# First group of an encoder block: six load pieces, per-half records, other banks, an early activation table

## The chip, the cores and the metric

The kernel runs on all 8 cores of one Trainium2 chip. Each core computes its own 2048 of 16384 tokens, with no traffic between cores. A run's time is that of the slowest core, in microseconds on the device; the measure is the median of the runs.

The engines of a core are TensorE (PE: matmuls, with PEld for its weight loads), VectorE (DVE), ScalarE (ACT), GpSimd (POOL) and SyncE (SP). POOL and SP issue the DMAs, which run on 16 DMA engines.

## The reference

One encoder layer on x of shape (1, 16384, 1024). What matters here is its first part:

```python
p = jnp.einsum('bsd,dn->bsn', x, w_in[l])
b_a, c_a, h_a = p[:, :, OFF_BA:OFF_CA], p[:, :, OFF_CA:OFF_HA], p[:, :, OFF_HA:OFF_UB]   # 1536 columns each
...
a = b_a * _centred_depthwise_conv(c_a * h_a, conv_w[l])     # width-3 conv along the tokens
bb = _spatial_gate(jax.nn.gelu(u_b), jax.nn.gelu(v_b), v_norm_g[l], v_norm_b[l], w_s[l], b_s[l])
y_a = jnp.einsum('bsc,cd->bsd', a, w_pa[l])
y_b = jnp.einsum('bsc,cd->bsd', bb, w_pb[l])
mix = jnp.einsum('bsd,de->bse', g_a * y_a + g_b * y_b, w_o[l])
x = _layernorm(ALPHA * x + mix, ln1_g[l], ln1_b[l])
hid = jnp.square(jax.nn.relu(jnp.einsum('bsd,df->bsf', x, w_ff1[l])))
x = _layernorm(ALPHA * x + jnp.einsum('bsf,fd->bsd', hid, w_ff2[l]), ln2_g[l], ln2_b[l])
```

So a channel of mixer A is the product of three projections of x: the first two (C and H) are multiplied, convolved over three neighbouring tokens, and multiplied by the third factor, B.

## The kernel before

A core takes its 2048 tokens in two halves of `T` = 1024 (`st` = 0, 1). For each it runs stage A (`stage_A`: the products of mixer A, with the units of mixer B between them), then `stage_YZ`, `stage_O`, `stage_F1` and `stage_F2`. All matmuls are bf16, 128 x 128 weights by 512 columns, into one of eight PSUM banks. The input stands transposed in SBUF as `xT` (eight row-blocks of 128 features by 1024 tokens; its storage is `regR`).

Weights come as numbered blocks of up to 512 KB through a ring of 8 slots (`ring`). `issue(i)` loads block i into slot i % 8 by a DMA on POOL's queue, which also turns float32 into bf16, and `release(i)` issues block i + 8 once the users of block i are through. A group `g` of stage A has two channel tiles of 128 (`ca` = 2g, 2g + 1) and three blocks: 3g and 3g + 1 hold the C and H columns of the lower and the upper four row-blocks, 3g + 2 those of B. So blocks 0, 1, 2 serve the first group, 3, 4, 5 group 1, and 6, 7, 8 group 2.

Order is written by hand. Every engine has a list in program order; `OP`, `PEG` (a run of matmuls, one record) and `DMA` add waits from the records (`Buf`) of what is read and written. A record knows only whole tiles: a writer waits for all readers and writers before it.

For a channel tile the work is: C and H for token half 0, then for half 1 (`ch_out`: ACT copies C out of PSUM into the product tile `hc`, DVE multiplies H into it), the edge columns from the neighbouring tokens (`xhT`, 4 columns, `halo_out`), `conv` (ACT fills the two edge columns of `hc` and writes the middle product into `cv`, two steps of DVE add the others), and two groups of B, whose results DVE multiplies with `cv` into `a_sb` (`b_out`).

The start differs, since everything has to be loaded first. `prologue` issues `xT` in four pieces of two row-blocks (512 KB each in bf16), each followed by the piece of blocks 0 and 1 for the same rows (256 KB each), then block 2, the edge columns `xhT`, blocks 3 to 7, the big weight `bigW` and `wsTb`. PE does 10 warm-up matmuls on zeros. `first_group` then keeps eight accumulations open, one in each bank, and works through them piece by piece; with the last piece each accumulation gets its last two matmuls and pairs of banks are handed to `ch_out`. Then come the four groups of B in banks 6, 7, 5, 4, the first two with the edge matmuls woven in (banks 0, 1), the two convs, and at the end the four `b_out`. Blocks 8, 9 and 10 are issued by `release` from there.

## Time and profile before

| | us |
|---|---|
| median of 3 runs | 1176.18 (1176.17 to 1176.6) |
| the profiled execution | 1173.57 |
| its span on core 0, the slowest | 1172.0 (cores: 1167.1 to 1172.0) |
| PE busy in that span | 1131.5 (97%) |
| DVE, ACT, POOL busy | 520.5, 274.7, 137.2 |

PE is busy almost everywhere, so the time is PE's matmuls plus what PE waits for. Busy times of the other engines say little by themselves. The profile names a line of the code for each instruction, but all matmuls stand on one line (L260) and all DMA issues on another (L143), as helpers record them; so one goes by tile names (`ring`, `regR`, `xhTs`) and by time. Times count from the start of the span. "Time to landing" runs from the start of an issue to the moment the data has arrived.

### The profile page before, as it was taken

What the parts mean: (1) busy time and instruction counts of PE and PEld (TensorE: products, weight loads), DVE (VectorE), ACT (ScalarE), POOL (GpSimd) and SP (SyncE); (2) the same over time, 40 slices, a digit from 0 to 9 for tenths busy, and PEclk for the clock granted to TensorE, in tenths of its full rate; (3) what the DMA queues carried; (4) which work ended last, traced back from release to release, by engine and by line L of the source; (5) the groups of instructions that cost most, each with busy time, mean ns of one, the idle gap of its engine ahead of it and who ended that gap; (6) DMA issues with size and microseconds to landing.
All of it is one profiled execution on the core that took longest, in us unless ns stands there. A gap on an engine that the chain in (4) does not pass through costs nothing.

```text
span 1172.0 us, 15316 instructions; the slowest of 8 cores (1167.1 to 1172.0 us)
## 1 busy us (share of the span) xinstructions
PE 1131.5 (97%) x5483; PEld 522.2 (45%) x5594; DVE 520.5 (44%) x741; ACT 274.7 (23%) x416; POOL 137.2 (12%) x252
## 2 busy tenths in 40 slices
PE   6899999999999999999998999999999999999996
PEld 2454444444444444444443444444444444444442
DVE  0545465322248433502188545642222853342347
ACT  0224422211125333100011443221111353330000
POOL 3002200000011010100120121000000101000012
PEclk8999999999999999999999999999999999999998
DMA  9975785455552384664448438554434307544402
GB/s 134 178 130 104 142 135 118 61 81 81 90 91 38 65 133 72 109 118 80 72 86 179 95 94 171 104 82 76 61 66 78 63 0 115 87 84 76 72 37 108
DMA packets 29594, 110.36 MB, mean 94 GB/s; under 512 B 3536, under 2 KB 3536, under 8 KB 29008
## 3 DMA queue, kind: packets, MB, share of 16 engines
q0 software_dynamic: 23616, 88.36, 47.4%
q1 hardware_dynamic: 5904, 21.02, 5.6%
q8 instruction: 46, 0.75, 0.2%
q14 instruction: 28, 0.23, 0.1%
HBM read 189.33 MB, written 8.39 MB: 169 GB/s over the span
## 4 chain that ended last, share of the span: by engine, by line
PE 88%; issue 4%; DMA 4%; DVE 3%; ACT 1%; POOL 0%; DVEq 0%; ACTq 0%; POOLq 0%
PE ps L260 87%; DMA ring<-wblk 4%; DVE regQ L725 1%; ACT regP L729 1%; DVE regQ L802 0%; DVE regP L486 0%; PE ps L263 0%; DVE t L481 0%; POOL ring L143 0%; POOL regR L143 0%; DVE st L727 0%; ACT t L480 0%; DVE regQ L804 0%; DVE st L734 0%; DVEq L129 0%
## 5 line engine op out<-in xcount | busy, mean ns | idle before, releaser
L260 PE MATMUL ps<-regR,ring 128*128 128x512 bf16 x2880 | 658.4, 380 | 19.3 <-DMA ring<-wblk 10.1
L260 PEld LDWEIGHTS ps<-regR,ring 128*128 128x128 bf16 x2944 | 285.5, 98 | 357.4 <-issue 25.4
L260 PE MATMUL ps<-ring,regP 128*128 128x512 bf16 x1003 | 220.2, 379 | 1.1
L143 POOL DMA_DIRECT2D ring<-wblk x150 | 80.5, 541 | 777.8 <-PE ps L260 775.3
L260 PEld LDWEIGHTS ps<-ring,regP 128*128 128x128 bf16 x1024 | 100.2, 98 | 120.8
L260 PE MATMUL ps<-regP,ring 128*128 128x512 bf16 x626 | 147.2, 379 | 0.7
L774 DVE TENSOR_TENSOR regP<-t 128x512 bf16<-128x512 f32 x128 | 88.0, 692 | 124.8 <-ACT t L773 124.8
L773 ACT ACTIVATE t<-ps 128x512 f32<-128x512 f32 x128 | 75.9, 597 | 134.6 <-PE ps L260 129.0
L260 PEld LDWEIGHTS ps<-regP,ring 128*128 128x128 bf16 x640 | 62.6, 98 | 75.5 <-issue 0.5
L812 DVE SCALAR_TENSOR_TENSOR regQ<-regQ,ps 128x512 f32<-128x512 f32 x32 | 22.0, 688 | 132.8 <-PE ps L260 132.6
L480 ACT ACTIVATE t<-ps 128x512 f32<-128x512 f32 x48 | 28.6, 598 | 195.8 <-PE ps L260 159.0
L481 DVE TENSOR_TENSOR t<-ps,t 128x512 f32<-128x512 f32 x48 | 33.0, 690 | 83.0 <-PE ps L260 43.4
L692 DVE TENSOR_TENSOR t<-ps,t 128x512 f32<-128x512 f32 x32 | 22.1, 692 | 96.4 <-ACT t L688 96.4
L694 DVE TENSOR_TENSOR t<-ps,t 128x512 f32<-128x512 f32 x32 | 22.1, 692 | 87.8 <-ACT t L690 87.8
L260 PE MATMUL ps<-bigW,regR 128*128 128x512 bf16 x250 | 56.9, 379 | 0.3
L260 PE MATMUL ps<-bigW,regP 128*128 128x512 bf16 x250 | 56.7, 379 | 0.3
L688 ACT ACTIVATE t<-ps,colv 128x512 f32<-128x512 f32 x32 | 22.0, 687 | 110.4 <-PE ps L260 110.4
L690 ACT ACTIVATE t<-ps,colv 128x512 f32<-128x512 f32 x32 | 22.0, 687 | 88.2 <-PE ps L260 88.2
L469 DVE SCALAR_TENSOR_TENSOR t<-t,colv,t 128x1024 f32<-128x1024 f32 x24 | 30.7, 1281 | 23.7 <-ACT t L467 23.4
L405 DVE BATCH_NORM_STATS2 stat<-regQ 128x6 f32<-128x512 f32 x32 | 22.2, 693 | 40.0 <-ACT regQ L617 23.4
L641 ACT ACTIVATE t<-ps 128x512 f32<-128x512 f32 x32 | 19.1, 597 | 81.4 <-PE ps L260 81.4
L260 PEld LDWEIGHTS ps<-bigW,regR 128*128 128x128 bf16 x256 | 24.8, 98 | 29.9
(60 smaller groups left out, 584.5 us busy)
## 6 DMA issues: line engine op xcount, KB each, us to landing
ring<-wblk POOLq DMA_DIRECT2D x130, 512.0 KB, 7.5
bigW<-wbig POOLq DMA_DIRECT2D x4, 2048.0 KB, 22.8
regQ<-x SPq DMA_DIRECT2D x16, 512.0 KB, 4.9
y<-regQ SPq DMA_DIRECT2D x16, 512.0 KB, 3.2
ring<-wblk POOLq DMA_DIRECT2D x16, 384.0 KB, 10.0
regR<-xT POOLq DMA_DIRECT2D x8, 512.0 KB, 14.2
ring<-wblk POOLq DMA_DIRECT2D x4, 256.0 KB, 14.6
t<-ln1g SPq DMA_DIRECT2D x2, 512.0 KB, 9.6
```

The costliest lines, as they stand in the source:

```text
L143: self.items.append(lambda e, out=out, in_=in_, sem=sem: e.dma_start(out=out, in_=in_).then_inc(sem, 16))
L260: return lambda e: e.matmul(out, lhsT=l, rhs=r, start=st, stop=sp_)
L405: OP(dve, lambda e, ap=ap, i=i: e.bn_stats(out=stt_[:, i * 6:(i + 1) * 6], in_=ap), reads=srcbufs, writes=[sB])
L469: OP(dve, lambda e: e.scalar_tensor_tensor(out=cv.t[:, 0:1024], in0=hc.t[:, 0:1024], scalar=colv[:, CV_CW0 + ca:CV_CW0 + ca + 1], in1=cv.t ...
L480: OP(act, lambda e: e.activation(out=hc.t[:, o:o + 512], in_=ps[:, bc, :], func=AF.Copy), reads=[bankB[bc]], writes=[hc.B])
L481: OP(dve, lambda e: e.tensor_tensor(out=hc.t[:, o:o + 512], in0=ps[:, bh, :], in1=hc.t[:, o:o + 512], op=ALU.mult), reads=[bankB[bh], hc.B ...
L688: OP(act, lambda e, bga=bga, sga=sga, oc=oc: e.activation(out=sga.t[:, :], in_=ps[:, bga, :], func=AF.Sigmoid, bias=colv[:, CV_BGA + oc:CV ...
L690: OP(act, lambda e, bgb=bgb, sgb=sgb, oc=oc: e.activation(out=sgb.t[:, :], in_=ps[:, bgb, :], func=AF.Sigmoid, bias=colv[:, CV_BGB + oc:CV ...
L692: OP(dve, lambda e, bya=bya, sga=sga: e.tensor_tensor(out=sga.t[:, :], in0=ps[:, bya, :], in1=sga.t[:, :], op=ALU.mult), reads=[bankB[bya] ...
L694: OP(dve, lambda e, byb=byb, sgb=sgb: e.tensor_tensor(out=sgb.t[:, :], in0=ps[:, byb, :], in1=sgb.t[:, :], op=ALU.mult), reads=[bankB[byb] ...
L773: OP(act, lambda e, b=b, r=r: e.activation(out=r.t[:, :], in_=ps[:, b, :], func=AF.Relu), reads=[bankB[b]], writes=[r.B])
L774: OP(dve, lambda e, r=r, fc=fc, hs=hs: e.tensor_tensor(out=hid[:, fc, hs], in0=r.t[:, :], in1=r.t[:, :], op=ALU.mult), reads=[r.B], writes ...
```

## The change

Five things, all around the first group:

- `PIECES` cuts the eight row-blocks of the first loads into six pieces of 1, 1, 2, 2, 1, 1. For both `xT` and the C and H weights the host now lays each piece out contiguously (`wfirst`, and `xT` by pieces), and the weight piece is issued ahead of the `xT` piece. The second half's `xT` is loaded in the same six pieces. Block 2 is loaded in two halves, one for each channel tile (`wbfirst`, `load_b0`).
- The last piece is one row-block, so each accumulation gets one matmul after it instead of two.
- `parts` gives a product tile three records, one for each token half and one for the edge columns, and `ch_out` uses the half's own. `conv` makes the middle product first and fills the edge columns after it.
- The four groups of B take banks 0, 1, 6, 7; the edge matmuls go with the second and third of them, into banks 4 and 5. The first tile's conv and `b_out` stand ahead of the second tile's conv. The main loop starts at bank 2 instead of 0.
- ACT runs a small Copy right at the start (`junk2`).

```diff
+PIECES = ((0, 1), (1, 1), (2, 2), (4, 2), (6, 1), (7, 1))
...
         def load_xT(st, c):
             wr = [xTB[c]] + (x1bB if c == 0 else [])
-            DMA(pool, xT[:, 2 * c:2 * c + 2, :].rearrange("p k n -> p (k n)"), xT_d[st * 128:(st + 1) * 128, 2 * c * T:(2 * c + 2) * T], xT_sem[c], writes=wr)
+            k0, n = PIECES[c]
+            r0 = st * 1024 + k0 * 128
+            DMA(pool, xT[:, k0:k0 + n, :].rearrange("p k n -> p (k n)"), xT_d[r0:r0 + n * 128, :].rearrange("(p k) n -> p (k n)", k=n), xT_sem[c], writes=wr)
 
         def load_w0(c):
-            issued.add(c // 2)
-            o = (c % 2) * 1024
-            DMA(pool, ring[:, c // 2, o:o + 1024], wb_d[(c // 2) * 128:(c // 2 + 1) * 128, o:o + 1024], w0_sem[c], writes=[w0B[c]])
+            k0, n = PIECES[c]
+            o = (k0 % 4) * 512
+            DMA(pool, ring[:, k0 // 4, o:o + n * 512], w0_d[k0 * 128:(k0 + n) * 128, :].rearrange("(p k) n -> p (k n)", k=n), w0_sem[c], writes=[w0B[c]])
+
+        def load_b0(j):
+            DMA(pool, ring[:, 2, j * 1024:(j + 1) * 1024], wb0_d[j * 128:(j + 1) * 128, :], wb0_sem[j], writes=[wb0B[j]])
...
         def prologue():
-            for c in range(4):
+            issued.update((0, 1, 2))
+            for c in range(len(PIECES)):
+                load_w0(c)
                 load_xT(0, c)
-                load_w0(c)
             OP(dve, lambda e: e.memset(regP[:, 0:512], 0.0), writes=[warmB])
+            OP(act, lambda e: e.activation(out=junk2[:], in_=regP[:, 0:8], func=AF.Copy), reads=[warmB])
...
-            issue(2)
+            load_b0(0)
+            load_b0(1)
...
+        def parts(tmp):
+            tmp.H = []
+            for _ in range(3):
+                b = Buf()
+                b.w = dict(tmp.B.w)
+                b.r = dict(tmp.B.r)
+                tmp.H.append(b)
+            return tmp
+
         def conv(st, ca, hc, cv):
+            OP(act, lambda e: e.activation(out=cv.t[:, 0:1024], in_=hc.t[:, 1:1025], func=AF.Identity, scale=colv[:, CV_CW1 + ca:CV_CW1 + ca + 1]),
+               reads=[hc.H[0], hc.H[1], hc.B, colvB], writes=[cv.B])
             OP(act, lambda e: e.activation(out=hc.t[:, 0:1026:1025], in_=hx[:, ca, 2 * st:2 * st + 2], func=AF.Copy),
-               reads=[hxB], writes=[hc.B])
-            OP(act, lambda e: e.activation(out=cv.t[:, 0:1024], in_=hc.t[:, 1:1025], func=AF.Identity, scale=colv[:, CV_CW1 + ca:CV_CW1 + ca + 1]),
-               reads=[hc.B, colvB], writes=[cv.B])
+               reads=[hxB], writes=[hc.H[2]])
...
-            OP(act, lambda e: e.activation(out=hc.t[:, o:o + 512], in_=ps[:, bc, :], func=AF.Copy), reads=[bankB[bc]], writes=[hc.B])
+            OP(act, lambda e: e.activation(out=hc.t[:, o:o + 512], in_=ps[:, bc, :], func=AF.Copy), reads=[bankB[bc]], writes=[hc.H[half]])
             OP(dve, lambda e: e.tensor_tensor(out=hc.t[:, o:o + 512], in0=ps[:, bh, :], in1=hc.t[:, o:o + 512], op=ALU.mult),
-               reads=[bankB[bh], hc.B], writes=[hc.B])
+               reads=[bankB[bh], hc.H[half]], writes=[hc.H[half]])
...
-            for n, (j, half, bbk) in enumerate(((0, 0, 6), (0, 1, 7), (1, 0, 5), (1, 1, 4))):
+            WB = ring[:, 2, :].rearrange("p (j k n) -> p j k n", j=2, k=8)
+            plan_b = ((0, 0, 0, None), (0, 1, 1, 0), (1, 0, 6, 1), (1, 1, 7, None))
+            for j, half, bbk, hj in plan_b:
...
+                if hj is not None:
+                    halo_out(hj, 4 + hj)
+                    conv(0, hj, hcs[hj], cvs[hj])
+                if hj == 0:
+                    b_out(0, 0, 0, cvs[0])
+                    b_out(0, 1, 1, cvs[0])
...
-            cur[0] = 0
+            b_out(1, 0, 6, cvs[1])
+            b_out(1, 1, 7, cvs[1])
+            cur[0] = 2
```

What this does to the instructions shows in three places. First, POOL's list in the prologue, from the first load on (names are the SBUF tile and the tensor in HBM, sizes are partitions by elements). Before:

```order
L143 DMA regR<-xT 128x2048
L143 DMA ring<-wblk 128x1024
L143 DMA regR<-xT 128x2048
L143 DMA ring<-wblk 128x1024
L143 DMA regR<-xT 128x2048
L143 DMA ring<-wblk 128x1024
L143 DMA regR<-xT 128x2048
L143 DMA ring<-wblk 128x1024
L143 DMA ring<-wblk 128x2048
L143 DMA xhTs<-xhT 128x32
L143 DMA ring<-wblk 128x2048 x5
```

After, from the third pair of loads on (two pairs of 128x512 and 128x1024 stand ahead of it):

```order
L144 DMA ring<-wfirst 128x1024
L144 DMA regR<-xT 128x2048
L144 DMA ring<-wfirst 128x1024
L144 DMA regR<-xT 128x2048
L144 DMA ring<-wfirst 128x512
L144 DMA regR<-xT 128x1024
L144 DMA ring<-wfirst 128x512
L144 DMA regR<-xT 128x1024
L144 DMA ring<-wbfirst 128x1024 x2
L144 DMA xhTs<-xhT 128x32
L144 DMA ring<-wblk 128x2048 x5
```

Fourteen loads stand ahead of `xhT` where nine stood, with the same bytes.

Second, PE's list from the last pieces of the first group to its first group of B. The names in brackets are the semaphores that an instruction waits for (`w0_`, `xT` and `wb0_` those of the pieces, `slot2` that of block 2, `ld_xh` that of the edge columns). Before:

```order
L260 MATMUL ps<-regR,ring 128x512 [waits w0_2,xT2]
L260 MATMUL ps<-regR,ring 128x512 x15
L260 MATMUL ps<-regR,ring 128x512 [waits w0_3,xT3]
L260 MATMUL ps<-regR,ring 128x512 x15
L260 MATMUL ps<-regR,ring 128x512 [waits slot2,ld_xh,s_act]
L260 MATMUL ps<-xhTs,ring 128x4 x2
```

After:

```order
L263 MATMUL ps<-regR,ring 128x512 [waits w0_4,xT4]
L263 MATMUL ps<-regR,ring 128x512 x7
L263 MATMUL ps<-regR,ring 128x512 [waits w0_5,xT5]
L263 MATMUL ps<-regR,ring 128x512 x7
L263 MATMUL ps<-regR,ring 128x512 [waits wb0_0,s_act]
L263 MATMUL ps<-regR,ring 128x512 x7
L263 MATMUL ps<-regR,ring 128x512 [waits ld_xh,s_dve,s_act]
L263 MATMUL ps<-xhTs,ring 128x4 x2
```

The last two pieces now have 8 matmuls each, and the edge matmuls moved from the first group of B to the second.

Third, DVE's list behind the four products of the first group (`t_0`, `t_1` are the product tiles, `t_2`, `t_3` the conv tiles, `regP` holds `a_sb`). Before:

```order
L476 TENSOR_TENSOR hx<-ps,hx 128x4 [waits s_pe,s_act]
L469 SCALAR_TENSOR_TENSOR t_2<-t_0,colv,t_2 128x1024 [waits s_act,ld_cv]
L471 SCALAR_TENSOR_TENSOR t_2<-t_0,colv,t_2 128x1024 [waits s_dve]
L476 TENSOR_TENSOR hx<-ps,hx 128x4 [waits s_pe,s_act]
L469 SCALAR_TENSOR_TENSOR t_3<-t_1,colv,t_3 128x1024 [waits s_act]
L471 SCALAR_TENSOR_TENSOR t_3<-t_1,colv,t_3 128x1024 [waits s_dve]
L486 TENSOR_TENSOR regP<-ps,t_2 128x512 x2
L486 TENSOR_TENSOR regP<-ps,t_3 128x512 [waits s_pe,s_dve]
L486 TENSOR_TENSOR regP<-ps,t_3 128x512 [waits s_pe]
```

After:

```order
L499 TENSOR_TENSOR hx<-ps,hx 128x4 [waits s_pe,s_act]
L492 SCALAR_TENSOR_TENSOR t_2<-t_0,colv,t_2 128x1024 [waits s_dve,s_act,ld_cv]
L494 SCALAR_TENSOR_TENSOR t_2<-t_0,colv,t_2 128x1024 [waits s_dve]
L509 TENSOR_TENSOR regP<-ps,t_2 128x512 [waits s_dve]
L509 TENSOR_TENSOR regP<-ps,t_2 128x512
L499 TENSOR_TENSOR hx<-ps,hx 128x4 [waits s_pe,s_act]
L492 SCALAR_TENSOR_TENSOR t_3<-t_1,colv,t_3 128x1024 [waits s_act]
L494 SCALAR_TENSOR_TENSOR t_3<-t_1,colv,t_3 128x1024 [waits s_dve]
L509 TENSOR_TENSOR regP<-ps,t_3 128x512 [waits s_dve]
L509 TENSOR_TENSOR regP<-ps,t_3 128x512 [waits s_pe]
```

The two products of the first tile with B moved ahead of the second tile's edge columns and conv.

## Rows read from the trace of the kernel before

**Rows 1.** Waits of PE: line, who for, us in total, times, longest.

```profile
PE ps L260 <- DMA ring<-wblk: 10.1, 5, 5.6
PE ps L260 <- DVE regP L486: 3.2, 3, 1.4
```

**Rows 2.** Stretches of the start: busy of each engine, granted clock, DMA share.

```profile
core 0: us, PE busy (x) PEld busy (x) DVE busy (x) ACT busy (x) POOL busy (x), PEclk, DMA share, GB/s
3.00:26.00 23.00, 15.79 (x55) 5.94 (x54) 0.00 (x0) 0.00 (x0) 8.44 (x19) 0.85 1.02 146
26.00:45.00 19.00, 15.98 (x94) 7.42 (x97) 7.99 (x11) 6.62 (x11) 1.59 (x3) 0.91 1.07 172
45.00:68.00 23.00, 22.39 (x139) 11.53 (x140) 12.65 (x25) 5.45 (x10) 1.59 (x3) 1.00 0.99 176
```

**Rows 3.** Timeline of POOL's issues: start us, us, instruction.

```profile
1.54 0.69 POOL L143 DMA_DIRECT2D regR<-xT  x1 [0.86 <-POOLq L147]
2.23 0.54 POOL L143 DMA_DIRECT2D ring<-wblk  x1
...
5.36 1.12 POOL L143 DMA_DIRECT2D ring<-wblk  x2
...
11.11 0.55 POOL L143 DMA_DIRECT2D wsTb<-wsT  x1
```

**Rows 4.** The second to eighth load, one by one: KB, us to landing.

```profile
ring<-wblk POOLq DMA_DIRECT2D x1, 256.0 KB, 9.2
regR<-xT POOLq DMA_DIRECT2D x1, 512.0 KB, 12.3
ring<-wblk POOLq DMA_DIRECT2D x1, 256.0 KB, 13.0
regR<-xT POOLq DMA_DIRECT2D x1, 512.0 KB, 15.5
ring<-wblk POOLq DMA_DIRECT2D x1, 256.0 KB, 16.2
regR<-xT POOLq DMA_DIRECT2D x1, 512.0 KB, 18.3
ring<-wblk POOLq DMA_DIRECT2D x1, 256.0 KB, 20.4
```

**Rows 5.** Issue and time to landing of block 4, then of block 8.

```profile
7.44 0.62 POOL L143 DMA_DIRECT2D ring<-wblk  x1
ring<-wblk POOLq DMA_DIRECT2D x1, 512.0 KB, 28.3
38.79 0.54 POOL L143 DMA_DIRECT2D ring<-wblk  x1 [27.13 <-PE ps L260]
ring<-wblk POOLq DMA_DIRECT2D x1, 512.0 KB, 28.9
```

**Rows 6.** Timeline of 26 to 33 us; brackets: idle time before, and what ended it.

```profile
26.05 3.61 PE L260 MATMUL ps<-regR,ring 128*128 128x512 bf16 x16 [1.66 <-DMA ring<-wblk]
26.73 1.28 ACT L480 ACT_TABLE_LOAD   x1 [26.73 <-PE ps L260]
...
31.60 0.60 ACT L480 ACTIVATE t<-ps 128x512 f32<-128x512 f32 x1 [1.00 <-DVE t L481]
...
32.34 0.38 PE L260 MATMUL ps<-regR,ring 128*128 128x512 bf16 x1 [2.68 <-ACT t L480]
```

**Rows 7.** Timeline of 36 to 48 us, four of its rows.

```profile
36.51 0.38 PE L260 MATMUL ps<-regR,ring 128*128 128x512 bf16 x1
...
36.78 0.38 PE L260 MATMUL ps<-regR,ring 128*128 128x512 bf16 x1
...
41.81 0.33 SPq L143 DMA_DIRECT2D t<-wsT  x1
...
47.59 0.38 PE L260 MATMUL ps<-regR,ring 128*128 128x512 bf16 x1 [0.51 <-DVE regP L486]
```

**Rows 8.** Timeline of PE at the start of group 2's B, window 72.6 to 74.

```profile
72.91 1.45 PE L260 MATMUL ps<-regR,ring 128*128 128x512 bf16 x6
```

**Rows 9.** Timeline of PE in the second half, window 630 to 690.

```profile
643.14 7.07 PE L260 MATMUL ps<-regR,ring 128*128 128x512 bf16 x32 [1.36 <-DVE regP L486]
```

More of the change, by code:

```diff
@@ L568, in stage_A @@
                 js = slice(j * 128, (j + 1) * 128)
[L569 removed]
+                hc = parts(t4())
                 cv = t4()
@@ L836, in stage_F2 @@
             if not last:
-                for c in range(4):
+                for c in range(len(PIECES)):
                     load_xT(st + 1, c)
```

57 lines of the change are left out of this document (32 added, 25 removed).

## The prediction

> **What bounds the kernel now.** I read the waits of TensorE (PE) first, then the stretches of the start, then the loads one by one, then the end of the first group, and last the place where the weight queue next meets PE.
>
> PE's own waits [rows 1] add up to 23 us of a 1172.0 us span, and the two biggest items are loads of `ring`, 10.1 us in 5 waits, and VectorE's third-factor product, 3.2 us in 3. One wait for ScalarE (ACT), 2.68 us, is in the first group [rows 6]. PE is otherwise in its matmuls, so the end moves only by what PE waits for at the start and by what the change touches inside the steady loops.
>
> The stretches [rows 2] show what the start is bound by. From 3 to 68 us the 16 DMA engines are busy all the time (shares 1.02, 1.07, 0.99). GpSimd (POOL) issues the last load of the prologue, `wsTb`, at 11.11 us [rows 3]; from then on the transfers only work off a queue in order. So for 68 us the landing of each block is fixed by how many transfers stand ahead of it, and PE can be early or late against that.
>
> Landings are the start of the issue [rows 3] plus the time to landing [rows 4]. The eight pieces start at 1.54, 2.23 and then every 0.52 us. From the first weight piece on they land at 11.4, 15.1, 16.3, 19.3, 20.5, 23.1 and 25.8 us. PE then does the last 16 matmuls from 26.05 [rows 6], ACT loads its table (1.28 us) and makes four copies that alternate with VectorE's products, and PE restarts at 32.34 after idling 2.68 us. The last copy starts at 31.60, because copy and product of one tile wait for each other.
>
> The next place is the decisive one [rows 5, 8]. Block 8 (the third factor of group 2) is issued at 38.79 and lands 28.9 us later, at 67.7 us. PE comes to it at 73.1 us: the row that starts at 72.91 holds the last matmul ahead of it and then its own. The slack is **5.4 us**. Block 4, which group 1 needs before its first matmul, lands at 7.44 + 28.3 = 35.7 us [rows 5], and PE comes to it at 41.8 (the SyncE load that waits for the end of the first group starts then [rows 7]).
>
> **The change, part by part.**
>
> *Pieces.* The eight loads become twelve, with the same bytes: 1, 1, 2, 2, 1, 1 row-blocks of 128 instead of 2, 2, 2, 2. Block 2 becomes two loads. POOL issues 5 more in front of everything else, 5 x 0.52 = 2.6 us, so that `wsTb` and all between start that much later. The twelfth piece starts near 7.4 us and lands after 25, so this is hidden by the queue; it would cost only if the queue ran dry. The gain: after the last piece PE has 8 matmuls left instead of 16, half of 3.61 us [rows 6], so **1.8 us**.
>
> The price is in the queue. The rows show no load of 128 KB, so I bound it. By bytes alone it is nothing. By the landings, a 512 KB piece took 3.62, 3.03 and 2.62 us after the one before (mean 3.09), and a 256 KB piece 1.22, 1.22 and 2.62 (mean 1.69). A fixed part per load is then 2 x 1.69 - 3.09 = **0.3 us**. The upper end: the dear small piece cost as much as a big one, 2.62 us, so that the fixed part is 2.6. The lower end: the cheap small piece against the cheapest big one, 2 x 1.22 - 2.62 = -0.2, so a small gain can't be excluded. I choose 0.3, the means, since one stall in three is what the rows have. That makes 4 x 0.3 = 1.2 us for the last piece (27.0 us instead of 25.8) and 5 x 0.3 = **1.5 us** for all that follows: block 4 at 37.2, block 8 at 69.2.
>
> A rule speaks against this edit. In the Trainium skill, "DMA: Bandwidth & Descriptors" (section "Anatomy of one DMA") gives each load a fixed part of about 2.0 us beside its bytes, and its rules ask for 1 MiB or more per load. If that part were paid in series, five more loads would by its figure (an estimate) put block 8 10 us later, 4.6 us past its slack, and the time at 1180.8. The trace does not bear it out, since pieces landed 1.22 us apart. As a mechanism of this kernel it is the rival *Slower* below.
>
> *Early table.* The 1.28 us table load moves to the first microseconds, where ACT idles until 26.73 [rows 6]. *Halves.* A copy no longer waits for the product of the other half, so four copies run back to back. *Banks.* The third factor's first group goes to bank 0, which the first copy has read long before PE gets there, instead of bank 6, which waited for the last copy. Together these remove the 2.68 us wait: bank 0 is free about 1 us after the last piece (a matmul and a copy of 0.60 [rows 6]), PE needs it after 1.8; bank 1 about 1.7 us after, needed at 3.6. What is late next is the first half of the third factor itself. It lands behind the last piece by about half of a 512 KB load, 1.5 + 0.3 us, just when PE wants it, and the edge columns `xhT` behind the second half, some 3.6 us after the last piece, again just in time. I allow half a microsecond. The granted clock averages 0.91 in 26 to 45 us [rows 2], so a part of that stretch, after the idle time, ran at the lower of the two levels, 1.2 GHz; this may go too, and I count it at nothing, as the queue covers it (below).
>
> *Order on VectorE.* The first pair of third-factor products now stands before the second conv, which frees banks 0 and 1 early; PE's wait of 0.51 us for a bank that they held [rows 7] should go. In exchange the second conv starts some 1.3 us later; nobody on PE needs it before group 1's third factor, 7 us after group 1 starts. The conv's middle product ahead of the edge copy changes nothing in the steady loop, since the next VectorE step waits for both and ACT makes both in a row. So the other two waits for this product, of 1.36 us each in the second half (one is shown [rows 9]), stay. The six loads of the second `xT` are issued a whole feed-forward stage before their use and are free, unless POOL is late with weights there, which costs 2 x 0.52 us at most.
>
> **The sum.** PE's path: last piece 27.0, plus 1.8, plus four groups of third factor: 32 matmuls at 7.07 us [rows 9], and for 16 of them two edge matmuls each, 0.27 us a step instead of 0.22 [rows 7], so 0.8 more. That is 36.7, with the allowance 37.2: the same time as block 4's landing, 37.2. From the start of group 1 to block 8 took 73.1 - 41.8 = 31.3 us, 0.5 of it the wait that goes: 30.8. PE would be at block 8 at 68.0. Block 8 lands at 69.2. So a **new wait** of 1.2 us appears there, and the queue sets the gain: 73.1 - 69.2 = **3.9 us**. The edits on PE's side are worth 73.1 - 68.0 = 5.1 us, of which 1.2 are lost to the queue. A half-clock spell of up to that length in the first group costs nothing, being inside this wait. Behind block 8 the next blocks are needed a channel tile and more later (six groups of 8 matmuls, over 10 us) and land about 3 us apart, so there is no second wait, and later work moves as a whole.
>
> Against the profiled execution: 1172.0 - 3.9 = 1168.1 span, 1.6 us around it as before (1173.57 - 1172.0). The median of the runs, 1176.18, is 2.6 above that execution; I subtract from the median: **1172.3 us**.
>
> **The rivals.**
>
> *The queue gets faster.* Contiguous sources or lucky pieces at 1.22 us let the fixed part be about zero or below. At zero block 8 lands at 67.7 and PE is there at 66.5 (block 4's 35.7 plus 30.8): 5.4 us. At -0.2 everything is 1 us earlier: 6.4. If the stalls went, as much as 7.5. That is 1168.7 to 1170.8. For it: two of three small pieces. Against it: the third, and that three whole blocks, contiguous already, take 35.7 - 25.8 = 9.9 us, 3.3 each and no less than the strided pieces' 3.09.
>
> *Gain eaten.* The fixed part is between 0.6 and 1.5 us a load; block 8 then lands at 70.7 to 75.2, and the result lies within 2.35 us of before. The same comes out where the halves don't help (the copies still alternate): PE's restart then keeps some 2.7 us, 70.7 at block 8, a gain of 2.4.
>
> *Slower.* Each load costs a fixed part in series, over 1.55 us: one mechanism, the weight queue up to block 8, five loads more. From 1.08 a load the slack of 5.4 is used up, and every 0.2 more is a microsecond lost. At the dear piece's 2.6 block 8 lands at 80.7 and the time is 1183.8. For it: the 2.62 row. Against: two of 1.22. It gets a chance for that one row in three, cut by what the mean of the three says.
>
> *It doesn't do what it says.* If ACT still loaded a table at its first copy, 1.28 us would return to PE's path and vanish in the 1.2 us wait; this moves nothing by itself.
>
> **How the numbers follow.** My forecast (fixed part 0 to 0.6; gain 2.4 to 5.4; 1170.8 to 1173.8) gets 0.55, the faster queue 0.18, the eaten gain 0.20, slower 0.07. The measurement can tell about 0.2%, 2.35 us. Faster: 0.55 + 0.18 = 0.73; same 0.20; slower 0.07. The range leaves out the slower case, the worse half of the eaten gain (0.10) and the best of the fast queue (0.03), 0.20 in all: 1169.2 to 1176.0.
>
> **What would show it.** Right: no wait of PE between the last piece and block 4; one wait of about 1 us for `ring` at 68 us; landings of block 4 and 8 near 37 and 69; no table load after 20 us. Wrong: PE waits for ACT or VectorE in 27 to 45 us (banks or halves misjudged), the last piece lands past 29 (price of small loads), or PE waits for `ring` again after 70 us.

## The result and the profile after

The changed kernel runs in 1169.77 us (median of 5, 1168.88 to 1170.39) against 1176.24 us for the kernel before in the same job: a ratio of 0.9943, interval 0.9928 to 0.9957, so 6.5 us less. The profiled execution took 1169.95 us. The forecast was 1172.3 with a range of 1169.2 to 1176.0; the gain is larger than the 3.9 us of its sum.

Cores first, since the time is that of the slowest.

```profile
core 0: 1166.4 us, clock 0.995
core 1: 1163.3 us, clock 0.995
core 2: 1163.5 us, clock 0.995
core 3: 1168.4 us, clock 0.995
core 4: 1162.7 us, clock 0.996
core 5: 1167.8 us, clock 0.995
core 6: 1163.3 us, clock 0.995
core 7: 1167.3 us, clock 0.995
```

In each pair (0 and 1, 2 and 3, and so on) one core is 3 to 5 us longer than the other. That was so before (1167.1 to 1168.0 against 1171.2 to 1172.0), but I had read core 0 alone. Which core of the pair it is changes from run to run, so below I give the mean of the shorter and of the longer cores, over all runs that a ratio uses. Executions in which the cores of one die ran at a lower clock and took over 1% longer are left out of all ratios and means. The two means tell kernels apart better than the time itself: with 16 to 44 pairs the error of a mean is 0.1 to 0.3 us. Here: 1162.9 and 1167.1 after, 1167.6 and 1171.7 in the profiled execution before.

The start on core 0, the core of the rows ahead of the prediction. First the stretches of [rows 2] (columns as there), after:

```profile
core 0: us, PE busy (x) PEld busy (x) DVE busy (x) ACT busy (x) POOL busy (x), PEclk, DMA share, GB/s
3.00:26.00 23.00, 16.07 (x61) 6.25 (x61) 0.00 (x0) 0.30 (x2) 11.05 (x24) 0.93 1.06 147
26.00:45.00 19.00, 18.67 (x128) 8.88 (x129) 11.79 (x17) 6.35 (x14) 1.60 (x3) 1.00 1.06 183
45.00:68.00 23.00, 22.14 (x137) 11.38 (x137) 10.02 (x18) 5.01 (x10) 1.59 (x3) 1.00 0.99 165
```

In 26 to 45 us PE was busy for 15.98 us [rows 2] and now for 18.67, and the granted clock rose from 0.91 to 1.00: the stretch at 1.2 GHz that followed PE's idle time on this core is gone. Idle time alone did not decide it: before, all eight cores idled 2.7 us for ACT there, six had a clock of 0.91 in this stretch, and cores 2 and 6 had 1.00. After, all eight have 1.00. What the lower clock cost is not shown apart from the rest. The engines and queues there, from the timeline (start us, us, engine, line; the brackets are idle time and what ended it):

```profile
1.81 1.28 ACT L444 ACT_TABLE_LOAD   x1 [1.81 <-DVE regP L443]
...
7.43 0.63 POOL L144 DMA_DIRECT2D regR<-xT  x1
...
10.02 0.67 POOL L144 DMA_DIRECT2D ring<-wblk  x1
...
24.64 5.85 PE L263 MATMUL ps<-regR,ring 128*128 128x512 bf16 x26
27.07 2.07 ACT L503 ACTIVATE t<-ps 128x512 f32<-128x512 f32 x4 [23.75 <-PE ps L263]
27.76 2.48 DVE L504 TENSOR_TENSOR t<-ps,t 128x512 f32<-128x512 f32 x4 [26.04 <-ACT t L503]
...
35.06 0.53 POOL L144 DMA_DIRECT2D ring<-wblk  x1 [20.78 <-PE ps L263]
...
36.36 0.33 SPq L144 DMA_DIRECT2D t<-wsT  x1
36.85 0.48 SPq L144 DMA_DIRECT2D t<-bsrow  x1
...
63.08 2.16 DVE L472 SCALAR_TENSOR_TENSOR Cc<-ps,colv,t 128x128 f32<-128x128 f32 x8 [7.46 <-DMA t<-bsrow]
65.15 1.28 DVE L492 SCALAR_TENSOR_TENSOR t<-t,colv,t 128x1024 f32<-128x1024 f32 x1
66.53 1.28 DVE L494 SCALAR_TENSOR_TENSOR t<-t,colv,t 128x1024 f32<-128x1024 f32 x1
67.92 1.29 DVE L509 TENSOR_TENSOR regP<-ps,t 128x512 bf16<-128x512 f32 x2
...
68.76 1.46 PE L263 MATMUL ps<-regR,ring 128*128 128x512 bf16 x6 [1.44 <-DVE regP L509]
```

Four of these rows issue a load: the last piece (7.43), block 4 (10.02), block 8 (35.06) and `bsrow` (36.85). Their issues in the same order, with KB and us to landing:

```profile
regR<-xT POOLq DMA_DIRECT2D x1, 256.0 KB, 18.7
...
ring<-wblk POOLq DMA_DIRECT2D x1, 512.0 KB, 26.3
...
ring<-wblk POOLq DMA_DIRECT2D x1, 512.0 KB, 32.5
...
t<-bsrow SPq DMA_DIRECT2D x1, 512.0 KB, 26.1
```

The table is loaded at 1.81 us, the last piece lands at 7.43 + 18.7 = 26.1, PE goes through the last pieces into B without a break, and the four copies run in one row (2.07 us) instead of alternating with VectorE [rows 6]. The first group ends at 36.36 (41.81 before, [rows 7]). There a small wait for block 4 is left (0.2 us on cores 0 and 4, 1.0 on core 6, none on the others). Then comes the new wait: PE is at group 2's B at 67.3 and goes on at 68.76. On this core the profile names VectorE, not the block. VectorE had stood for 7.46 us behind `bsrow`, the bias row that SyncE loads after `wsT` and that lands at 36.85 + 26.1 = 63.0; then it has 2.16 + 2 x 1.28 us to do before the product at 67.92 that frees PE's bank. Block 8 had landed at 35.06 + 32.5 = 67.6.

The other cores differ. On cores 1, 2, 3 and 7 VectorE ends the wait too, on core 6 there is none, and on cores 4 and 5 block 8 ends it. Core 5:

```profile
68.78 1.45 PE L263 MATMUL ps<-regR,ring 128*128 128x512 bf16 x6 [1.33 <-DMA ring<-wblk]
```

On those two cores PE goes on about 0.25 us after the block's landing. By that (an estimate from the landings of all cores) block 8 alone would have held PE for about 0.5 us on core 0, where the wait is 1.44, and for about 0.8 us in the mean of the eight, where it is 1.19; the rest is VectorE behind `bsrow`.

Two more places matter. On a shorter core (core 1), at the start of stage F2 and in the second half's stage A, after:

```profile
476.04 9.22 PE L263 MATMUL ps<-ring,regP 128*128 128x512 bf16 x42 [0.95 <-ACT t L805]
...
625.74 10.52 PE L263 MATMUL ps<-regR,ring 128*128 128x512 bf16 x48 [1.04 <-DVE regP L509]
637.47 2.75 PE L263 MATMUL ps<-regR,ring 128*128 128x512 bf16 x12 [1.21 <-DVE regP L509]
```

The 0.95 us at the start of F2 is new and stands on all eight cores. The other two stood at 1.35 and 1.36 before ([rows 9] is one of them).

The waits of PE over the whole span, on the two cores of one pair, first the shorter (core 2), then the longer (core 3); columns as in [rows 1]:

```profile
PE ps L263 <- DMA regR<-xT: 6.0, 3, 3.5
PE ps L263 <- DVE regP L509: 4.0, 3, 1.8
...
PE ps L263 <- DMA regR<-xT: 7.0, 3, 3.7
PE ps L263 <- DMA ring<-wblk: 3.5, 4, 1.2
```

What makes the longer core is for the most part `ring`: waits for weight blocks, in stage YZ of both halves (3.5 of the 4.9 us between these two cores; one row of the four, at 814 us):

```profile
814.22 1.89 PE L263 MATMUL ps<-regR,ring 128*128 128x512 bf16 x8 [1.07 <-DMA ring<-wblk]
```

### The profile page after: what moved, and what is told of

Its sections match the earlier page's. It is cut to its first block, busy times and chain, and to the rows that moved or that the text cites. A ratio compares the mean times of both kernels' runs of the same rounds, so it can differ in the third digit from the quotient of the medians.

```text
span 1168.4 us, 15456 instructions; the slowest of 8 cores (1162.7 to 1168.4 us)
## 1 busy us (share of the span) xinstructions
PE 1135.6 (97%) x5594; PEld 521.7 (45%) x5594; DVE 520.6 (45%) x741; ACT 272.6 (23%) x417; POOL 140.8 (12%) x259
## 4 chain that ended last, share of the span: by engine, by line
PE 83%; DMA 8%; DVE 4%; issue 3%; ACT 1%; POOL 1%; DVEq 0%; ACTq 0%; SPq 0%; POOLq 0%
PE ps L263 83%; DMA ring<-wblk 4%; DMA t<-bsrow 2%; DMA xhTs<-xhT 2%; DVE regQ L757 1%; DVE regQ L834 1%; ACT regP L761 1%; POOL ring L144 1%; DVE regP L509 0%; PE ps L266 0%; DVE t L492 0%; POOL regR L144 0%; DVE t L504 0%; ACT t L488 0%; DVE Cc L472 0%
## 5 line engine op out<-in xcount | busy, mean ns | idle before, releaser
L144 POOL DMA_DIRECT2D ring<-wblk x145 | 77.5, 540 | 770.7 <-PE ps L263 766.7
```

Of the source, the lines that this page charges most:

```text
L144: self.items.append(lambda e, out=out, in_=in_, sem=sem: e.dma_start(out=out, in_=in_).then_inc(sem, 16))
```

## The experiments

Theory **Q**: after the change the start is bound at group 2's B, by the queue of loads (block 8 and `bsrow`), so what PE wins earlier ends there. Its rival **R**: what PE wins in the first group reaches the end. All ran beside the kernel before, whose shorter and longer cores were at 1167.6 and 1172.0 to 1172.1 in each of the three series of four (e1 to e4, e5 to e8, e9 to e12), so that the columns can be compared across them, with one reserve. The changed kernel itself was run only in the first job and in that of e5 to e8, and its shorter cores came out at 1162.9 and 1161.6 while the kernel before stood at 1167.6 both times (in the first job by its profiled execution). So a comparison with e5 out of another series (e1 to e4, e9 to e12) carries an error of some tenths of a us that no interval states; those of e6, e7 and e8 with e5, and all those with the kernel before, are of one job.

| | ratio to before (interval) | shorter cores | longer cores |
|---|---|---|---|
| e1 old loads | 0.9977 (0.9967 to 0.9987) | 1163.2 | 1168.7 |
| e2 four contiguous pieces | 0.9952 (0.9939 to 0.9965) | 1162.1 | 1166.7 |
| e3 old banks and DVE order | 0.9935 (0.9922 to 0.9948) | 1161.2 | 1164.5 |
| e4 one record per tile | 0.9950 (0.9936 to 0.9964) | 1162.8 | 1165.6 |
| e5 the changed kernel | 0.9940 (0.9926 to 0.9954) | 1161.6 | 1164.9 |
| e6 bigW behind block 8 | 0.9935 (0.9922 to 0.9948) | 1160.9 | 1164.3 |
| e7 banks moved back in YZ | 0.9931 (0.9917 to 0.9945) | 1161.3 | 1164.3 |
| e8 six strided pieces | 0.9972 (0.9961 to 0.9984) | 1163.7 | 1167.9 |
| e9 new banks, loop at 0, bigW late | 0.9939 (0.9926 to 0.9953) | 1161.3 | 1164.8 |
| e10 old banks, bigW late | 0.9934 (0.9920 to 0.9947) | 1160.9 | 1164.1 |
| e11 before, contiguous pieces | 0.9992 (0.9983 to 1.0001) | 1166.7 | 1171.3 |
| e12 late table | 0.9944 (0.9931 to 0.9956) | 1162.2 | 1165.4 |

### The loads: e1, e2, e8, e11

**e1** puts the old loads back into the changed kernel: four pieces read out of the old layouts, `xT` first, block 2 whole.

```diff
-PIECES = ((0, 1), (1, 1), (2, 2), (4, 2), (6, 1), (7, 1))
+PIECES = ((0, 2), (2, 2), (4, 2), (6, 2))
...
-            DMA(pool, xT[:, k0:k0 + n, :].rearrange("p k n -> p (k n)"), xT_d[r0:r0 + n * 128, :].rearrange("(p k) n -> p (k n)", k=n), xT_sem[c], writes=wr)
+            DMA(pool, xT[:, 2 * c:2 * c + 2, :].rearrange("p k n -> p (k n)"), xT_d[st * 128:(st + 1) * 128, 2 * c * T:(2 * c + 2) * T], xT_sem[c], writes=wr)
...
-                load_w0(c)
                 load_xT(0, c)
+                load_w0(c)
```

> The changed kernel with the loads as they were: four strided pieces of two row-blocks, xT ahead of its weights, block 2 in one load; banks, records and the early table stay changed. Theory Q (behind the first group PE is held at the start of group 2's third factor, by block 8's landing near 67.6 us and by VectorE, which sits behind the bias rows `bsrow` until 63 us; what PE gains earlier is used up there): the last piece lands near 25.8 us, PE ends the first group 1 us later than the changed kernel, 37.3 instead of 36.4 us on core 0, comes to block 8 near 68.3 instead of 67.3, still waits there a little, and the time is that of the changed kernel within 1 us (1169.3 to 1170.8). Rival R (every microsecond won in the first group reaches the end; the pieces are worth the 8 matmuls that they take off the tail): 1.5 to 2 us slower than the changed kernel, 1171.3 to 1171.8.

Measured: the shorter cores end 1.6 us later than the changed kernel's on the same footing (e5), the longer ones 3.8 later. The first number speaks for R: with the old loads PE comes to group 2's B later, and on these chips it finds little to wait for there (0.1 us in the mean of the cores, in e5 0.25). The second number neither theory had forecast; 2.3 us of it are more waiting in the second half's stage YZ (800 to 900 us; see *Longer cores* below).

**e2** keeps the new order and the contiguous layout, with four pieces: only the line `PIECES` of e1's diff.

> The changed kernel with four contiguous pieces of two row-blocks instead of six (weights first, block 2 in two halves as changed). The prediction's price: a fixed part of 0.3 us per load would land the last piece and block 4 some 0.6 us earlier than with six. By what the changed kernel's trace shows (block 8 lands at 67.6 us with five more loads as it did without) the fixed part is nothing: last piece within 0.3 us of 26.1, block 8 within 0.5 of 67.6. Theory Q: time within 1 us of the changed kernel, since PE's arrival at block 8, 1.7 us later, meets a wait there that is shorter by as much. Rival R: 1.7 us slower.

Measured: shorter cores 0.5 us later than e5, longer 1.8. The last piece lands at 25.1 us in the mean of the cores, with six pieces (e5) at 25.3. But with four pieces PE stands and waits for it, 0.7 to 1.7 us on all eight cores (core 2):

```profile
25.08 5.12 PE L263 MATMUL ps<-regR,ring 128*128 128x512 bf16 x23 [0.73 <-DMA regR<-xT]
```

With six it is still at the piece before and waits on none. The first group ends at 36.7 (e2) and 35.7 us (e5) in the mean; of this 1.0 us, 0.4 is lost again in e5 by waiting for block 4, and 0.5 reaches the end on the shorter cores. So the smaller last piece gives PE a head start, and about half of it arrives: less than R's 1.7, and more than Q's nothing.

**e8** keeps six pieces and reads them out of the old layouts, in which a partition's row of one piece stands beside that of the others.

```diff
-            DMA(pool, xT[:, k0:k0 + n, :].rearrange("p k n -> p (k n)"), xT_d[r0:r0 + n * 128, :].rearrange("(p k) n -> p (k n)", k=n), xT_sem[c], writes=wr)
+            DMA(pool, xT[:, k0:k0 + n, :].rearrange("p k n -> p (k n)"), xT_d[st * 128:(st + 1) * 128, k0 * T:(k0 + n) * T], xT_sem[c], writes=wr)
...
-            DMA(pool, ring[:, k0 // 4, o:o + n * 512], w0_d[k0 * 128:(k0 + n) * 128, :].rearrange("(p k) n -> p (k n)", k=n), w0_sem[c], writes=[w0B[c]])
+            DMA(pool, ring[:, k0 // 4, o:o + n * 512], wb_d[(k0 // 4) * 128:(k0 // 4 + 1) * 128, o:o + n * 512], w0_sem[c], writes=[w0B[c]])
```

> The changed kernel, six pieces in the new order, but read out of the old layouts, where a piece of a partition's row stands beside the other pieces. Theory Q: the loads cost their bytes only, so the last piece lands at 26 us and the undisturbed cores end within 0.5 us of the changed kernel. Rival S (contiguity matters): the last piece lands 1 us or more later. On the open question of why the old loads lengthened the DMA waits of stage YZ: if it was the layout of xT in HBM, the disturbed cores are 2 us or more longer than in the changed kernel here too; if it was the order or the undivided block 2, they are as in the changed kernel.

Measured: rival S. Shorter cores 2.1 us later than e5, longer 3.0. The last piece lands at 27.6 us in the mean and in four cores, one in each pair, at 28.5 to 29.8. One such core (core 2), PE's waits for the pieces:

```profile
16.81 3.61 PE L263 MATMUL ps<-regR,ring 128*128 128x512 bf16 x16 [1.95 <-DMA regR<-xT]
20.78 3.61 PE L263 MATMUL ps<-regR,ring 128*128 128x512 bf16 x16 [0.36 <-DMA regR<-xT]
26.57 6.74 PE L263 MATMUL ps<-regR,ring 128*128 128x512 bf16 x23 [2.18 <-DMA regR<-xT]
```

Its last piece is issued at 7.43 as in the changed kernel and lands at 29.6:

```profile
regR<-xT POOLq DMA_DIRECT2D x1, 256.0 KB, 22.2
```

The same core in e5, same job, goes through the pieces without a break from 15.73, and its last piece lands 4 us earlier:

```profile
15.73 12.64 PE L263 MATMUL ps<-regR,ring 128*128 128x512 bf16 x50 [3.06 <-DMA regR<-xT]
```

```profile
regR<-xT POOLq DMA_DIRECT2D x1, 256.0 KB, 18.2
```

The distance within a pair is there at the start in e8 for the most part (up to 3.6 us at 70 us), in e1 it comes in YZ, so what lengthens e1's longer cores is not answered by the layout alone.

**e11** is the kernel before with contiguous sources for its four pieces, nothing else.

```diff
-            DMA(pool, ring[:, c // 2, o:o + 1024], wb_d[(c // 2) * 128:(c // 2 + 1) * 128, o:o + 1024], w0_sem[c], writes=[w0B[c]])
+            DMA(pool, ring[:, c // 2, o:o + 1024], w0_d[c * 128:(c + 1) * 128, :], w0_sem[c], writes=[w0B[c]])
```

(and `xT` likewise, laid out by pieces).

> The kernel before, with one thing changed: its four load pieces of xT and of the first weights lie contiguously in HBM (order, sizes and all else as before). Theory C (the layout of the sources is what the late core of a pair suffers from): the last piece of the late core lands 0.5 to 1.5 us earlier (before: 25.0 to 27.4 us over the cores), and the late cores end 1 us or more nearer to the other core of their pair than the 4.4 us of before; time 1 to 1.5 us lower. Rival (layout matters only for pieces of one row-block): no core ends more than 0.5 us earlier and the distance in a pair stays at 4 to 5 us.

Measured: 0.9 us on the shorter cores and 0.8 on the longer, so the distance in a pair stays (4.6 us). Theory C is wrong in what it was made for, and its rival too had said that no core would end more than 0.5 us earlier; the layout is worth 0.9 us with pieces of two row-blocks.

The four together price the loads. Mean landing of the last piece: strided, four pieces 25.95 (e1), six 27.6 (e8): 0.4 us for each of the four more loads. Contiguous, four 25.3 (e11), six 25.3 (e5): nothing. At block 4, five loads more: strided 36.1 and 37.2, contiguous 34.8 and 35.6, so 0.2 each in the strided layout. In the contiguous one it is at most 0.2, and more likely near nothing, as six other runs with six contiguous pieces (e3, e4, e6, e9, e10, e12) have 34.8 to 35.1.

### What the first group gains from: e3, e4, e12

**e3** puts the old banks and the old VectorE order back, and starts the main loop at bank 0.

```diff
-            plan_b = ((0, 0, 0, None), (0, 1, 1, 0), (1, 0, 6, 1), (1, 1, 7, None))
+            plan_b = ((0, 0, 6, 0), (0, 1, 7, 1), (1, 0, 5, None), (1, 1, 4, None))
...
-                if hj == 0:
-                    b_out(0, 0, 0, cvs[0])
-                    b_out(0, 1, 1, cvs[0])
...
-            b_out(1, 0, 6, cvs[1])
-            b_out(1, 1, 7, cvs[1])
-            cur[0] = 2
+            for j, half, bbk in ((0, 0, 6), (0, 1, 7), (1, 0, 5), (1, 1, 4)):
+                b_out(j, half, bbk, cvs[j])
+            cur[0] = 0
```

> The changed kernel with the third factor of the first group in the old banks and order (6, 7, 5, 4, edge matmuls in the first two groups, the four products with the third factor at the end, main loop from bank 0). Loads, half records and early table stay. PE must wait at the first of these groups for the fourth copy (about 0.7 us after the last matmul) and for the edge columns, which land some 3.6 us after the last piece: PE waits 1 to 1.5 us there, and 0.5 to 1 us later for a bank that a late product holds. Theory Q: PE comes to block 8 1.5 to 2 us later than the changed kernel (68.8 to 69.3 on core 0), the wait there is gone, and the time is 0 to 1 us above the changed kernel's. Rival R: 1.5 to 2.5 us above.

Measured: PE waits 0.8 us for ScalarE at 27 to 29 us (0.9 to 1.4 for `xhT` on other cores), a little less than expected, and the second wait that I expected, for a bank, isn't there. The wait at 67 us is not gone either (0.3 to 1.1 us on six cores). But the shorter cores are no later than the changed kernel's: the 0.95 us at F2 is not there. **e10** below takes this up.

**e4** gives a product tile one record again.

```diff
-            for _ in range(3):
-                b = Buf()
-                b.w = dict(tmp.B.w)
-                b.r = dict(tmp.B.r)
-                tmp.H.append(b)
+            b = Buf()
+            b.w = dict(tmp.B.w)
+            b.r = dict(tmp.B.r)
+            tmp.H = [b, b, b]
```

> The changed kernel with one record for a whole product tile, so that copies and products of a tile alternate as before. In the prediction the halves were one of three edits that together remove the 2.68 us wait. With the new banks I now expect that they do nothing for PE: bank 0 is free after the first copy, bank 1 after the first product, banks 4 and 5 after the third copy (ends some 2.9 us after the last piece, needed after 3.6) and the third product. Both theories: no wait of PE for ScalarE after 27 us, time within 0.5 us of the changed kernel. If PE waits 1 us or more there, the halves were needed after all.

Measured: at the start nothing changes (no core idles for more than 0.33 us between 26 and 45 us), since the first two groups of B go to banks 0 and 1, of which the first copy has read one and the first product the other, long before PE needs them. In the second half the old waits are back (core 1):

```profile
624.87 10.52 PE L263 MATMUL ps<-regR,ring 128*128 128x512 bf16 x48 [1.37 <-DVE regP L508]
636.75 3.61 PE L263 MATMUL ps<-regR,ring 128*128 128x512 bf16 x16 [1.36 <-DVE regP L508]
```

All idle time of PE on this core between 560 and 800 us is 2.79 us here and 2.25 in the changed kernel, between 900 and 1100 us 2.56 and 2.23: the halves are worth 0.9 us, all of it in the second half. The shorter cores end 1.2 us later than e5's, which is more than the 0.5 I expected; the other 0.3 is the wait at 67 us (0.53 in the mean, in e5 0.25).

**e12** leaves out the early Copy on ScalarE.

```diff
-            OP(act, lambda e: e.activation(out=junk2[:], in_=regP[:, 0:8], func=AF.Copy), reads=[warmB])
```

> The changed kernel without the early Copy on ScalarE, so that its table is loaded at the first copy, behind the last piece. The prediction's rival 'it doesn't do what it says' held that 1.28 us return to PE's path in the first group and vanish again in the wait at block 8. Theory Q: a wait of 0.5 to 1.3 us for ScalarE appears at 27 to 30 us, the wait at 67 us (0 to 1.8 us by core) shrinks by as much, and the shorter cores end 0 to 0.7 us later than the changed kernel's. Rival R (all of it reaches the end): 1.0 to 1.3 us later.

Measured, on core 1 and alike on all eight:

```profile
26.43 1.28 ACT L502 ACT_TABLE_LOAD   x1 [26.43 <-PE ps L263]
27.72 2.07 ACT L502 ACTIVATE t<-ps 128x512 f32<-128x512 f32 x4
...
28.46 1.89 PE L263 MATMUL ps<-regR,ring 128*128 128x512 bf16 x8 [0.61 <-ACT t L502]
```

Of the 1.28 us, 0.61 come to PE, and the shorter cores end 0.6 us later than e5's. That lies in the range given for Q, but by R's mechanism: the wait at 67 us hardly shrinks (mean over the cores 0.21 us, in e5 0.25), there was little cover left, and the 0.61 reached the end.

### The place at 67 us: e5, e6

**e5** is the changed kernel once more, in the same job as e6 to e8.

> The changed kernel as it is, as the measure for the other runs of this chip. All theories expect 0.9943 of the kernel before, within 0.0015, with the same three places: a wait of 0.7 to 1.9 us at group 2's third factor (arrival 67 to 68 us), 0.95 us at 477 us (the start of F2), and in one core of each pair some 3 to 5 us of DMA waits in stage YZ (240 to 310 and 810 to 880 us).

Measured: the ratio as expected; the wait at group 2's B is 0.25 us in the mean of the cores, in the first result 1.19 us, because block 8 lands at 65.6 instead of 67.8 in the mean, and VectorE has `bsrow` at 60.4 instead of 63.1 (core 0).

**e6** moves the big load behind block 8.

```diff
-            load_big(0)
...
                     release(0)
+                    load_big(0)
                     release(1)
```

> The changed kernel, with the load of bigW moved from the prologue to between the issue of block 8 and that of block 9, so that block 8 and the bias row bsrow have no 16 KB packets ahead of them. Theory Q (PE is held at group 2's third factor by block 8 and by VectorE, which stood behind bsrow): block 8 lands near 52, bsrow near 50, VectorE does its bias column before it is wanted, the wait at 67 to 68 us goes, and the time is 1.0 to 1.5 us below the changed kernel. Rival R (the early wait does not matter, since what PE wins is taken by later DMA waits, or DMA is no bound there): no difference above 0.3 us, or the wait comes back at block 9 or 10, which now stand behind bigW.

Measured: Q as to the mechanism, though the edit does not tell its two parts apart, since block 8 too lands earlier (53.6 instead of 65.6 us in the mean). `bsrow` takes 14.5 us to land, where it took 26.1 in the first result:

```profile
t<-bsrow SPq DMA_DIRECT2D x1, 512.0 KB, 14.5
```

VectorE does its bias column at 55.32, and PE goes through group 2's B without a wait, on every core (this is core 0):

```profile
55.32 2.16 DVE L471 SCALAR_TENSOR_TENSOR Cc<-ps,colv,t 128x128 f32<-128x128 f32 x8 [1.14 <-PE ps L263]
...
65.73 6.63 PE L263 MATMUL ps<-regR,ring 128*128 128x512 bf16 x30
```

The size was less than expected: 0.7 us on the shorter cores, 0.6 on the longer, and the ratios of e5 and e6 overlap. On this chip only 0.25 us of waiting were left to remove there; the rest of the 0.7 I can't place. (In the profiled execution the last piece lands 0.6 us earlier on e6's shorter cores than on e5's; but e9 and e10 have the same edit and land it at 25.0 and 25.4 us in the mean, so this is not shown to be its effect.)

### The banks: e7, e9, e10

**e7** shifts the order of banks at the start of the first stage YZ.

```diff
         def stage_YZ(st):
+            if st == 0:
+                cur[0] = (cur[0] + 4) % 6
```

> The changed kernel, with the order of banks moved back by four at the start of the first half's stage YZ, so that F2 again meets a last F1 group in a bank that it does not use first. Theory B (the wait of 0.95 us at 477 us is a side effect of starting the main loop at bank 2): that wait falls below 0.2 us and the time is 0.7 to 1.0 us below the changed kernel. Rival: the wait is for ScalarE's speed at the end of F1 and stays at 0.7 us or more whatever the bank, or goes to another place between 440 and 500 us; time unchanged.

Measured: the wait at F2 is gone, so it is the bank; but 0.89 us for VectorE stands in its place at 204 us, at the start of YZ (core 1), and the shorter cores gain 0.3 us, the longer 0.7:

```profile
204.63 2.75 PE L263 MATMUL ps<-regP,ring 128*128 128x512 bf16 x12 [0.89 <-DVE t L675]
```

**e9** starts the main loop at bank 0 with the new banks in the first group, and has bigW behind block 8 (e6's edit).

```diff
-            cur[0] = 2
+            cur[0] = 0
```

> The changed kernel, with the main loop started at bank 0 as before (the first group keeps its new banks), and bigW loaded behind block 8. Theory Q+B: neither the wait at 67 us (0 to 1.8 by core in the changed kernel) nor that of 0.95 us at 477 us is left, nothing takes their place at 204 us, and the shorter cores of the pairs end 1.5 us earlier than the changed kernel's, 7.5 us below before's. Rival (the bank phase costs elsewhere): PE waits 0.5 us or more for VectorE at the first channel tile of group 1 (36 to 40 us), where banks 0 and 1 are still being read, and the gain is under 1 us.

Measured: the rival. Nothing at F2, nothing at 67 us, but 1.39 us on all eight cores at 35 us, where bank 0 still holds B of the first tile (core 2):

```profile
36.50 1.67 PE L263 MATMUL ps<-regR,ring 128*128 128x512 bf16 x7 [1.39 <-DVE regP L508]
```

**e10** has the old banks and VectorE order of e3 and bigW behind block 8.

> As the run before it, with bigW behind block 8 and the main loop from bank 0, but with the first group's old banks and old VectorE order too. It prices the part 'banks and VectorE order' without its side effect at F2. If that part is worth what the prediction held (waits of 0.8 to 1.4 us at 27 to 29 us removed), the shorter cores end 0.8 to 1.4 us later than with the new banks, since no queue wait at 67 us covers it any more. Rival: block 4 (landing 35 to 37 us) covers it, and the two kernels end within 0.3 us of one another.

Measured: 0.8 us of waiting at 28 us (ScalarE, core 1; up to 1.6 for `xhT`), nothing at 67 and 477 us; shorter cores 1160.9, longer 1164.1. That is e6 (1160.9, 1164.3), which differs in the banks, in VectorE's order and in the bank where the main loop starts, all three of which go together here. So the new banks with their order win 0.8 us in the first group and their start bank loses 0.95 at F2: together they are worth nothing. Neither of the two answers I had written down fits, as I had left out that e9 would wait for bank 0. By their cores e6 and e10 are the best of the versions, and equal (0.7 and 0.6 to 0.8 us below e5), though their ratios are not apart from the changed kernel's beyond the intervals.

## Why the prediction came out as it did

**What bounds the start, and the new wait.** Right in place; right in size by luck. PE came to group 2's B at 67.3 us (forecast 68.0) and went on at 68.76 (forecast 69.2); over the eight cores the wait was 1.19 us (forecast 1.2). But block 8 landed at 67.6 and not at 69.2: on this core the 1.5 us of the five loads came to nothing, and by itself the block would have left a wait of some 0.8 us in the mean. VectorE behind `bsrow` brought it to the forecast's 1.2. So the account was wrong in what ends the wait. I followed POOL's queue only. `bsrow` comes over SyncE's queue, and VectorE's list has its bias column ahead of the products that free PE's bank. Before, that was late too, but PE was later. "The queue sets it" should have named two landings and the engine behind one of them. e6 removes both and the wait goes.

**The price of a load.** The 0.3 us per load is the term that was mis-sized: the last piece landed at 26.1 instead of 27.0, block 4 at 10.02 + 26.3 = 36.3 instead of 37.2. The rows it came from were strided pieces, and for those it was about right: e1 and e8 give 0.4 at the last piece and 0.2 at block 4. The change makes them contiguous, and then it is 0 and at most 0.2. The rival *The queue gets faster* had this as its first reason, with 0.18. From the last piece on, PE's path was about as worked out: 10.2 us to the start of group 1 (26.1 to 36.36), forecast 10.2; from there to group 2's B 31.0, forecast 30.8. The first agreement includes the half microsecond allowed for late edge columns, which on this core went elsewhere: PE was still at the piece before and began the last one about 0.5 us after it had landed.

**The rule against small loads.** By the Trainium skill, "DMA: Bandwidth & Descriptors" (section "Anatomy of one DMA"), each load has a fixed part of about 2.0 us; the forecast held that the trace does not bear it out in series, and e5 against e11 agrees: at most 0.2 us per load in a full queue.

**Table, halves, banks "together remove the 2.68 us".** They do, but not by the shares I had in mind. The halves do nothing there beside the new banks (e4); leaving them out with the old banks was not run. The early table is 0.6 us (e12), the banks 0.8 (e10 against e6), which leaves 1.3 us of the 2.68 that no single removal shows. The half microsecond that I allowed for late edge columns was needed for them on one core (0.63 on core 3, none on core 0).

**"The other two waits stay."** Wrong. They fell from 1.35 and 1.36 to 1.04 and 1.21, and the idle time of the second half's stage O by 0.3; e4 shows the halves as the cause. (The first half's stage O lost 0.3 as well, and e4 does not bring that back; its cause is not shown.) I had argued from `conv`, which indeed waits for both, and forgotten that `ch_out` works with one half while the other is still being made.

**What I did not see.** Starting the main loop at bank 2 was priced only where it happens. The order of banks runs on through all stages, and some 440 us later F2, which uses fixed banks, meets one that the last group of F1 still holds: 0.95 us. e7 and e9 show that the bank is the cause.

**The sum.** Between profiled executions the gain was 1173.57 - 1169.95 = 3.6 us, close to the 3.9 of the sum; between medians in that job it was 6.5, since the profiled execution before lay 2.6 below its median and the one after did not. So the step that was off, within the range, is "I subtract from the median" without asking how the cores vary. On the shorter cores, which the YZ waits leave nearly alone, it was 4.7 us in the first job and 6.0 in the later ones. Of the 1.3 between these 0.9 is the wait at 67 us (1.19 against 0.25 us): where the queue is quicker Q has little to hold back, and R comes true. On the longer cores the gain was 4.6 and 7.1; what it has beyond the shorter ones in the later jobs, 1.1 us, lies in the second half's stage YZ.

**Longer cores.** That one core in each pair loses up to 3 us in a stage YZ was in the trace before (idle time of PE in 235 to 330 and 800 to 900 us: at most 0.5 us each on the shorter cores, 0 to 1.1 and 1.3 to 2.8 us on the longer ones), and I did not look at it, taking core 0 for the kernel. The distance went from 4.5 to 3.3 us in e5, 4.2 in the first result, and stayed at 4.5 to 5.5 in the versions with four pieces (e1, e2, e11). The traces place the difference: the longer cores idle 1.9 to 2.9 us in 800 to 900 us in the four traces with four pieces (before, e1, e2, e11), and 0.4 to 1.2 in the ten with six, e8 among them, so it goes by the number of pieces and not by the layout. The first half's YZ shows no such division. Nor does the change touch that stage's own code; what differs is when POOL issues the weight blocks. With four pieces it is late once at 862 to 870 us and issues three released blocks in a row, and the longer cores then wait for a block at 875 to 880 us; with six it issues two there. A longer core of e2 and one of e5:

```profile
865.08 1.58 POOL L144 DMA_DIRECT2D ring<-wblk  x3 [26.90 <-PE ps L263]
```

```profile
863.07 1.06 POOL L144 DMA_DIRECT2D ring<-wblk  x2 [25.16 <-PE ps L263]
```

With six pieces POOL is late some 28 us earlier instead (a gap of 2.2 to 2.7 us and two issues in a row, at 831 to 840 us), where PE has its blocks already. So the loads that the change added, which the forecast held to be free behind the start, go with a lateness of POOL at a harmless place: an effect that the forecast did not price, and that came in its favour by luck. That the late issue makes the longer cores wait is read from the traces, no run moved it alone, and why POOL is late at those places is open.

## What to carry to other kernels

A wait that has been removed exposes the next landing on any queue, and the engine that stands behind it: list all loads in flight at that place, not only those of the queue that was the bound. A price read from loads of one layout holds for that layout; here contiguous pieces were free where strided ones cost 0.4 us each at the last piece. A rotating counter of banks is shared by the whole program, so a new start value has to be followed to every stage that uses fixed banks. And a kernel on eight cores is as slow as its longest core: read the waits of a longer core too, far behind the place of the change.

## What the hardware showed that I had not expected

**Layout of a load's source.** With six pieces, four of them of one row-block, equal in bytes and in the length of a partition's row, the last piece landed 2.3 us later in the mean (27.6 against 25.3 of the same job) when the rows stood 32 KiB apart for `xT` and 8 KiB for the weights instead of one behind the other, and by about 4 us on one core of each pair. The Trainium skill, "DMA: Bandwidth & Descriptors" (section "Latency and other measured facts"), tells of slower copies at row pitches of 2 MiB and more, with nearly the full rate at 512 KiB, and advises to pad the pitch or to lay tiles out contiguously. That there is a loss at the much smaller pitches here is what the runs add; its cause was not tested.

**Two queues take turns.** One 512 KB load on SyncE's queue took 26.1 us with bigW ahead of block 8 on POOL's queue and 14.5 us with bigW behind it. The same page (section "Queues, rings and completion order") says that a DMA engine switches between queues a packet at a time; the two numbers agree, since the load had to share its way either with bigW's packets or with those of the blocks, but no run changed the packets alone.

**One core of a pair.** The distance between the two cores of a pair grows in stage YZ of each half, mostly by up to 3 us (4.9 in one pair of e1), and stays put in between, in all fourteen traces; part of it can arise at the start (up to 3.6 us in e8). The Trainium skill, "HBM Reference" (section "Specifications (TRN2)"), has the two cores share the bandwidth of one domain. That fits, but no run here loaded one core alone.
